# Identity matmuls into idle PSUM banks at barriers, turns of heads and attention starts of a hybrid decoder layer

**Trace summary.** How to read it: one execution, slowest core, us unless ns; L and a number is a source line. 1 busy time by engine, 2 the same in 40 slices (tenths; PEclk the granted TensorE clock), 3 DMA queues, 4 the chain that set the end, 5 groups by cost and what they waited for, 6 DMA issues and landing times.

```text
span 1247.7 us, 23057 instructions; the slowest of 8 cores (1242.6 to 1247.7 us)
## 1 busy us (share of the span) xinstructions
PE 1073.8 (86%) x6422; PEld 482.5 (39%) x6504; DVE 893.1 (72%) x1343; ACT 872.3 (70%) x1405; POOL 351.1 (28%) x633
## 2 busy tenths in 40 slices
PE   2878887999996978889897987778999978999998
PEld 1542333444442432222254544433433433444444
DVE  5768888999998757677747655629876556778743
ACT  3757886999996658899954755688999586443300
POOL 3353333344445751000034266600000100223300
PEclk9988998999997988999989998989999999999999
DMA  8512331144557610000034462130000311666896
GB/s 223 167 37 64 75 69 35 28 109 123 150 146 177 122 41 14 2 1 2 1 71 104 144 182 73 60 135 1 1 1 2 102 35 56 203 190 195 224 310 224
DMA packets 158090, 121.55 MB, mean 97 GB/s; under 512 B 36496, under 2 KB 131856, under 8 KB 157712
## 3 DMA queue, kind: packets, MB, share of 16 engines
q1 hardware_dynamic: 141552, 90.18, 27.5%
q10 hardware_dynamic: 16416, 29.89, 7.0%
HBM read 87.34 MB, written 28.31 MB: 93 GB/s over the span
## 4 chain that ended last, share of the span: by engine, by line
PE 56%; ACT 13%; issue 11%; DVE 10%; DMA 4%; POOL 2%; SPq 1%; PEldq 1%; ACTq 1%; DVEq 0%; PEld 0%; POOLq 0%
PE bank L325 34%; PE bank L1077 7%; PE bank L1091 3%; ACT sb_pT L1010 3%; PE bank L1100 3%; PE bank L1269 2%; ACT sb_keep L1010 2%; PE bank L1255 2%; DMA sb_stg<-w_in 2%; DVE sb_keep L1306 2%; ACT sb_keep L1353 2%; PE bank L1102 2%; POOL sb_wb L274 1%; SPq L295 1%; PE bank L741 1%
## 5 line engine op out<-in xcount | busy, mean ns | idle before, releaser
L325 PE MATMUL bank<-sb_wb,sb_hT 128*128 128x512 bf16 (+2 forms) x1003 | 197.3, 352 | 23.5 <-DVEq L80 7.8
L1407 DVE TENSOR_SCALAR_CACHE_REDUCE sb_keep<-sb_irow,sb_bmid 128x384 bf16<-128x384 f32 (+2 forms) x144 | 169.8, 1246 | 4.9 <-POOL sb_bmid L1370 3.5
L1010 ACT ACTIVATE sb_pT<-bank 128x1024 bf16<-128x1024 f32 (+3 forms) x176 | 151.9, 905 | 16.2 <-PE bank L1081 7.6
L1010 ACT ACTIVATE sb_keep<-bank 128x1024 bf16<-128x1024 f32 (+3 forms) x160 | 134.0, 919 | 13.7 <-PE bank L1077 12.2
L325 PEld LDWEIGHTS bank<-sb_wb,sb_hT 128*128 128x128 bf16 x1024 | 94.8, 102 | 112.6 <-issue 38.9
L1021 DVE TENSOR_TENSOR sb_keep<-sb_keep,sb_maskT 128x1024 bf16<-128x1024 bf16 (+3 forms) x160 | 97.0, 625 | 45.9 <-ACT sb_keep L1010 45.0
L274 POOL TENSOR_TENSOR sb_wb<-sb_stg,sb_gk 128x1024 bf16<-128x1024 f32 (+1 forms) x42 | 78.8, 1882 | 78.1 <-DMA sb_stg<-w_in 38.9
L1077 PE MATMUL bank<-sb_qbT,sb_kbT 96*128 96x512 bf16 (+3 forms) x320 | 87.4, 355 | 14.2 <-ACT sb_pT L1010 12.4
L274 POOL TENSOR_TENSOR sb_wg<-sb_stg,sb_gk 128x1024 bf16<-128x1024 f32 x9 | 17.5, 1947 | 280.7 <-DMA sb_stg<-w_in 178.2
L1289 ACT ACTIVATE sb_keep<-bank 128x1024 bf16<-128x1024 f32 (+3 forms) x86 | 76.8, 917 | 23.6 <-PE bank L1255 22.1
L325 PE MATMUL bank<-sb_yT,sb_wbn 128*128 128x512 bf16 x376 | 88.2, 379 | 0.8 <-PEq L80 0.4
(11 more groups left out here) (263 smaller groups left out, 2096.3 us busy)
## 6 DMA issues: line engine op xcount, KB each, us to landing
sb_stg<-w_in SPq DMA_DIRECT2D x57, 512.0 KB, 5.1
sb_keep<-x SPq DMA_DIRECT2D x16, 512.0 KB, 5.7
ga<-sb_maskT SPq DMA_DIRECT2D x32, 256.0 KB, 2.7
out<-sb_oo ACTq DMA_DIRECT2D x32, 256.0 KB, 5.4
sb_hg<-ga ACTq DMA_DIRECT2D x29, 256.0 KB, 4.1
sb_hr<-gb ACTq DMA_DIRECT2D x25, 256.0 KB, 4.3
sb_stg<-w_br SPq DMA_DIRECT2D x24, 256.0 KB, 4.4
sb_wb<-x SPq DMA_DIRECT2D x17, 256.0 KB, 7.3
```

The costliest lines, as they stand in the source:

```text
L325: inst = pe.matmul(ps_ap, lhsT=lhs_of(kc), rhs=rhs_of(kc), start=(kc == 0), stop=(kc == kch - 1))
L1010: act.activation(out=pT[n % NP][:, :, lo:hi], in_=pairs[n % 2][:, :, lo:hi], func=AF.Exp, scale=float(scale)).then_inc(at_p.s, 1)
L1407: dve.tensor_scalar(out=jv[r][:, 0:(i + 1) * 128], in0=row(i), scalar1=mid[:, c:c + 1], scalar2=0.0, op0=ALU.is_ge, op1=ALU.add, accum_out ...
```

**Timings so far.**

- time, median of 3 runs: 1254.33 us (1252.1 to 1255.6)
- time of the profiled execution: 1248.87 us
- span of its slowest core: 1247.7 us (cores 1242.6 to 1247.7)
- busy: PE, PEld: 1073.8 us (86%), 482.5 us (39%)
- busy: DVE, ACT, POOL: 893.1 us (72%), 872.3 us (70%), 351.1 us (28%)
- mean granted TensorE clock of that core: 0.957
- chain that ended last: PE 56%, ACT 13%, issue 11%, DVE 10%, DMA 4%

**Reference program.**

```python
h = rms_norm(x, g_norm)                                  # x (8, 2048, 1024)
q_a, k_a, v_a, q_i, k_i, w_i, z_a, c_q, c_kv, k_rope, z_b, q_m, z_m, gate_logits = split(h @ w_in)
# A: 8 heads of 64; an indexer picks the top 256 keys of each query
index = einsum('bhqs,bqh->bqs', relu(qi . ki) * 64**-0.5, w_i * 8**-0.5)   # causal
o_a = softmax(q_a . k_a over top_k(index, 256)) @ v_a    # q_a, k_a normed and partly rotated
# B: latent attention, 8 heads of 96 (64 + 32 rotary), values of 64, causal
q_b = rms_norm(rms_norm(c_q, g_cq) @ w_uq); k_nope, v_b = rms_norm(c_kv, g_ckv) @ w_ukv
o_b = softmax(q_b . rms_norm([k_nope, k_rope])) @ v_b
# M: 4 heads of 128 into 256 memory tokens
o_m = softmax(rms_norm(q_m) . k_m) @ v_m
ys = [o_a * silu(z_a), o_b * silu(z_b), o_m * silu(z_m)]
merged = sum_n sigmoid(gate_logits_n) * (ys[n] @ w_branch[n])
return x + merged @ w_out
```

**Modification.** A helper, pe_busy, issues matmuls of the identity with a part of hT into a bank that holds nothing needed; their results are never read. It is called between the drain and the waits of five barriers (13, 4, 12, 6 and 4 matmuls); ahead of the second pair of index keys (14 of 256 columns); in the heads of branch A ahead of the first projection that waits for the gates' banks (14), ahead of the first turn (24) and the last two (5 and 10); ahead of one turn of the latent stage (6); in the key heads at the second tile (4) and the query heads' last two turns (6 each); and in each of the first three steps of attention A (4 each) and B (3 each). Those without a width have 512 columns. Nothing else is changed but that the heads of branch A take one more wait, on the same semaphore at a lower count, ahead of the 14.

```diff
--- before.py
+++ after.py
@@ -75,12 +75,17 @@
 
         stage_end = sig("stage_end")
 
-        def barrier():
+        def barrier(meanwhile):
             for e in (pe, act, dve, pool, sp):
                 e.drain().then_inc(stage_end.s, 1)
             stage_end.b += 5
+            pe_busy(*meanwhile)
             for e in (pe, act, dve, pool, sp):
                 e.wait_ge(stage_end.s, stage_end.b)
+
+        def pe_busy(bank, count, width=512):
+            for _ in range(count):
+                pe.matmul(bank[:, 0:width], lhsT=identb[:, :], rhs=hT[:, 0, 0:width], start=True, stop=True, skip_group_check=True)
 
 
         def weave(parts):
@@ -103,13 +108,13 @@
                 yield key
                 next(gen)
 
-        def run(*stages):
+        def run(*stages, meanwhile=(None, 0)):
 
             for name in ("sp", "pool", "pe", "act", "dve"):
                 weave([(gens[name], lo, hi) for gens, leave, lo, hi in stages if name in gens])
             for gens, leave, lo, hi in stages:
                 leave()
-            barrier()
+            barrier(meanwhile)
 
 
         gk = sbt(es, "gk", [128, 27], F32)
@@ -514,6 +519,9 @@
                     yield t + 0.0
                     if t >= 1:
                         pe.wait_ge(kx_out.s, t)
+                    if t == 1:
+                        wait_hT(pe, 1)
+                        pe_busy(pairs[1][:, 0, :], 14, 256)
                     for a in range(2):
                         i = 2 * t + a
                         wait_hT(pe, i)
@@ -698,7 +706,7 @@
             return (ring(st, "lhhb", [128, 2, 512], BF16, 2), ring(st, "lhsq", [128, 2 * H, d], F32, 2),
                     ring(st, "lhss", [128, 2 * H], F32, 2), ring(st, "lhrs", [128, 2 * H], F32, 2), None, None, None)
 
-        def heads_stage(memory, items, X, srcT, H, d, rw, begun=0, square_after=None, out_after={}, turn_after=None):
+        def heads_stage(memory, items, X, srcT, H, d, rw, begun=0, square_after=None, out_after={}, turn_after=None, bank_out=None):
 
             N = 8 * len(items)
             hb, sq, ss, rs, rf, m1, m2 = memory
@@ -722,6 +730,8 @@
                         if t >= nx:
                             pe.wait_ge(lh_free.s, lo[lh_free] + t - nx + 1)
                         if t == begun and turn_after is not None:
+                            pe.wait_ge(bank_out[0], bank_out[1])
+                            pe_busy(pairs[2][:, 0, :], 14)
                             pe.wait_ge(turn_after[0], turn_after[1])
                         if t >= begun:
                             for a in range(2):
@@ -732,6 +742,11 @@
                             pe_weight_done(name)
                     u = t - 2
                     if 0 <= u < N:
+                        if turn_after is not None:
+                            if u == 0:
+                                pe_busy(pairs[2][:, 0, :], 24)
+                            elif u >= N - 2:
+                                pe_busy(X[(N - 3) % nx][:, 0, :], (5, 10)[u - N + 2])
                         pe.wait_ge(lh_free.s, lo[lh_free] + u + 1)
                         pe.wait_ge(done.s, lo[done] + u + 1)
                         if u >= 1:
@@ -943,7 +958,7 @@
         LAG = 3
         NP = 6
 
-        def attention_stage(st, steps, pe_score_pass, pe_value_pass, span_of, scale, mask_of, yTn, crossed=False, dve_inverse=lambda step: False, y_there=None, memory=None):
+        def attention_stage(st, steps, pe_score_pass, pe_value_pass, span_of, scale, mask_of, yTn, crossed=False, dve_inverse=lambda step: False, y_there=None, memory=None, begin_busy=0):
 
 
             if memory is None:
@@ -983,6 +998,8 @@
                 for n in range(N + LAG):
                     if n < N:
                         pe_scores(n)
+                    if n < LAG:
+                        pe_busy(pairs[3][:, 0, :], begin_busy)
                     if n >= LAG:
                         pe_values(n - LAG)
                     yield (n + 1) / L
@@ -1461,7 +1478,7 @@
             dve_mask_start()
             nothing = lambda: None
             run(part(({"pool": pool_signs(), "pe": pe_index(), "act": act_rows_then_deviation(), "dve": dve_index()}, nothing)),
-                part(load_stage(["va", "za"], [(win_d[0:1024, C_G + dc * 128:C_G + (dc + 1) * 128], 8, 128, gw[:, dc], GK_NORM, gate_w if dc == 7 else None, None) for dc in range(8)]), 0.1, 0.95))
+                part(load_stage(["va", "za"], [(win_d[0:1024, C_G + dc * 128:C_G + (dc + 1) * 128], 8, 128, gw[:, dc], GK_NORM, gate_w if dc == 7 else None, None) for dc in range(8)]), 0.1, 0.95), meanwhile=(banks[0], 13))
 
             irow_b = irow_all[:].bitcast(BF16)
             qaT = irow_b[:, 0:8192].rearrange("p (b t) -> p b t", b=4)
@@ -1493,12 +1510,13 @@
             run(part(({"act": act_search(), "pool": pool_search(), "dve": dve_search()}, nothing)),
                 part((plain, plain_leave)), *apart_z, part(ka_begin, None, None), part(ka_tables, None, None),
                 part(heads_stage(a_memory, [("ka", (CK, SK), kaT, GC_KA), ("qa", (CQ, SQ), qaT, GC_QA)], [pairs[0], pairs[1], pairs[3]], hT, 8, 64, 16, 2,
-                                 (ix_sel.s, sel_done(ROWS_TEMP)), {0: (ix_sel.s, sel_done(ROWS_KA)), 8: (ix_sel.s, 14)}, (vg_out.s, plain_out)), 2.0, 5.0),
+                                 (ix_sel.s, sel_done(ROWS_TEMP)), {0: (ix_sel.s, sel_done(ROWS_KA)), 8: (ix_sel.s, 14)}, (vg_out.s, plain_out), (vg_out.s, plain_out - 3)), 2.0, 5.0),
                 part(({"dve": dve_select([1.9] * 5 + [at(0.5)] * 2 + [at(1.5)] * 2 + [at(2.5)] * 2 + [at(3.5), at(4.5), at(5.5)])}, nothing), None, None),
                 part(({"sp": sp_turn_masks([1.9] * 4 + [1.95] * 6 + [2.05] * 4)}, nothing), None, None),
                 part(({"sp": placed(qa_load["sp"], (0.885, 0.905, 0.945, 0.965)), "pool": placed(qa_load["pool"], (0.925, 0.945, 0.98, 1.2))}, nothing), None, None),
                 part(half_tables_stage((at(4.5), at(5.5)), [(vg_out.s, plain_out)] + [(g_.s, plain_sent) for g_ in gate_spill], CQ, SQ, 0, 8, G_QNA), None, None),
-                part(({"sp": placed(cq_load[0]["sp"], (at(7.5), at(8.5), at(9.5))), "pool": placed(cq_load[0]["pool"], (at(9.5), at(11.5), at(13.5)))}, nothing), None, None))
+                part(({"sp": placed(cq_load[0]["sp"], (at(7.5), at(8.5), at(9.5))), "pool": placed(cq_load[0]["pool"], (at(9.5), at(11.5), at(13.5)))}, nothing), None, None),
+                meanwhile=(pairs[1][:, 0, :], 4))
 
             def mask_A(step):
                 c, b, j = step
@@ -1509,8 +1527,8 @@
             part_memory = ([keep[:, 512 * k:512 * k + 512].bitcast(BF16).rearrange("p (a t) -> p a t", a=2) for k in range(NP)],
                            [keep[:, 3072 + 512 * k:3584 + 512 * k] for k in range(2)], [keep[:, 4096 + 512 * k:4608 + 512 * k] for k in range(2)])
             run(part(attention_stage(None, pair_steps, pair_scores(lambda h: qaT[(h % 2) * 64:(h % 2) * 64 + 64, h // 2, :], lambda h: kaT[(h % 2) * 64:(h % 2) * 64 + 64, h // 2, :]),
-                                     pair_values(vau), causal_span, 64 ** -0.5, mask_A, yT[0], memory=part_memory)),
-                part(load_stage(["ckv"])))
+                                     pair_values(vau), causal_span, 64 ** -0.5, mask_A, yT[0], memory=part_memory, begin_busy=4)),
+                part(load_stage(["ckv"])), meanwhile=(banks[0], 12))
         es_mask.close()
         es_va.close()
 
@@ -1568,6 +1586,8 @@
                     u = t - 3
                     if 0 <= u < NT:
                         pe.wait_ge(cx_bf.s, u + 1)
+                        if u == 15:
+                            pe_busy(pairs[0][:, 1, :], 6)
                         if u >= 1 and u != 14:
                             pe.wait_ge(cx_out.s, min(u, 14))
                         for b in range(5):
@@ -1697,6 +1717,8 @@
                     if 0 <= u < NT:
                         pe.wait_ge(bh_free.s, lo[bh_free] + u + 1)
                         if not keys:
+                            if u >= 14:
+                                pe_busy(banks[1], 6)
                             pe.wait_ge(bh_rot.s, lo[bh_rot] + u + 1)
                         if u >= 1:
                             k = sum(evac_on_act(x) for x in range(u))
@@ -1709,6 +1731,8 @@
                         inst.then_inc(bh_tr.s, 1)
                     if 1 <= t < NT:
                         if keys:
+                            if t == 1:
+                                pe_busy(banks[1], 4)
                             pe.wait_ge(bh_v.s, lo[bh_v] + t)
                         elif t >= 2:
                             pe.wait_ge(bh_raw.s, lo[bh_raw] + t - 1)
@@ -2009,7 +2033,7 @@
                     run(part(tables_stage([(CB, SB, 8, 16, G_KNB)]), -2.0, -1.0), part(latent_stage(ps_, cqT, ckvT, krope, krss, CB, SB, krsq, kr_b)), part(ups_stage, 0.1, 1.0),
```

(6 more changed lines are left out.)

**Estimate beforehand.** The prediction took real matmuls at half clock behind TensorE's idle waits as the lost time. Its gains came to about 12 us, less a third for overrun and the search stage: 8 us, giving 1246 us, range 1239 to 1254.

**After the run.** Change in run time: -0.46%.

| | before | after |
|---|---|---|
| median time | 1254.33 us | 1247.63 us |
| ratio of the two | | 0.9954, 95% interval 0.9935 to 0.9974 |
| mean granted clock, mean of 8 cores | 0.962 | 0.983 |
| mean span of the 8 cores in the profiled execution | 1245.2 us | 1240.6 us |

The changed kernel is 0.46% faster by this ratio and 6.7 us or 0.53% by the medians; forecast was 0.66% (1246 us). One of the five executions of the changed kernel ran slow on one die (1375.67 us); it counts in the median and not in the ratio. The ratio is that of the means of the other executions, 1247.48 to 1253.26 us, with the profiled one of the kernel before (1248.87 us) among them, which brings it nearer to 1.

The account below looks back on a forecast made before the run.

Parts of the forecast that it names:

- Half clock and half speed: Behind TensorE's idle waits at barriers or turns: its clock has fallen to half, so the first real matmuls run at half speed.
- The search stage: Window behind the first lengthened barrier: 28 matmuls at clock 0.69, priced at 0.21 us each, 5.9 of 8 us; 2.1 us lost.
- The doubt that it might be lost: Long search stage: ScalarE (8.00) and VectorE (7.88) are as full as PE (7.95), so its 2 us may be lost.
- The latent stage: Start of the latent stage: 19 matmuls priced at 0.21 us each against 5.12 us busy; 1.1 us lost.
- a 5.0 us wait: Barrier behind the first attention: the 12 matmuls added there were to take 2.5 us of this wait.
- The second attention: Its beginning, at clock 0.72 with PE 7.06 and ScalarE 5.59 us busy: a gain of 1.5 us.
- The first attention: Its beginning, clock 0.50, PE 3.3 us busier than at full clock, ScalarE 6.35 us busy: 2.5 us over two windows.
- The heads of branch A: Three waits for GpSimd, 10.6 us together; a faster clock behind them gives perhaps 2 us.
- The 24: Matmuls added ahead of the first turn: they take 5.0 us of a wait of at most 5.6 us.
- The key heads: Start of the key heads: 17 matmuls priced at 0.21 us each against 6.50 us busy; 2.9 us lost.
- 12 us less a third: Whole kernel: gains of about 12 us, a third off for overrun and the full search stage, leaving 8 us.
- Slower by overrun: Clock falls anyway, added matmuls take 0.42 us each and overrun, nothing returned: about 1261 us; chance of slower 0.10.

**Why the prediction was right in sum and wrong in most of its terms.**

**The main cause.** Where TensorE had stood idle at a barrier its clock fell to the half level, and the stage behind began with real matmuls at half speed. At the barriers ahead of the search stage and ahead of the latent stage, the clock of each of the eight cores was at the half level for 3.4 to 6.8 us before. Matmuls of no use, run in the wait, keep it at 1.00 in every core. This pays where TensorE itself sets the pace behind the wait. These two barriers bring nearly all: with matmuls at them alone the kernel had a ratio of 0.9966 to the kernel before, where all places together had 0.9954, and all the other places without these two had 0.9998. That the clock does it and not some new order of instructions is shown by the kernel in which each added matmul was cut to 16 columns: ratio 1.0010, clock 0.68 behind the barrier, as slow as before.

**Half clock and half speed.** The prediction had the first real matmuls behind a wait run at half speed, and that was right. Behind the first of these barriers, in core 0, 14 real matmuls of 512 columns took 5.97 us before, 0.43 each, and 34 take 7.50 us now, 0.22 each. Of the kernel before:

```profile
207.37 5.97 PE L325 MATMUL bank<-sb_wb,sb_hT 128*128 128x512 bf16 x14 [3.96 <-DVEq L80]
```

The Trainium skill, "TensorE: Matmul & The Clock Gate", section "Wait — 56ns, not 53.3ns?", gives 426.7 and 215.7 ns for this size at the two levels, and the trace agrees.

**The search stage, forecast 2.1 us, gave 2.7.** The doubt that it might be lost, because ScalarE and VectorE are as full as TensorE later in the stage, did not come true. In the first window (208 to 216 us) ScalarE was busy for only 3.88 us before: it was waiting for TensorE's banks, so all three engines begin their full stretch earlier. Core 0 before, ScalarE:

```profile
210.66 0.60 ACT L887 ACTIVATE sb_qiT<-bank 128x512 bf16<-128x512 f32 x1 [1.73 <-PE bank L325]
213.65 0.60 ACT L887 ACTIVATE sb_qiT<-bank 128x512 bf16<-128x512 f32 x1 [2.39 <-PE bank L325]
```

This balanced stage passes on what its opening gains. From ScalarE's instruction 300 to 480 it takes 123.2 us before and 123.4 after. The size was short because the window from 208 us leaves out the first slow matmuls, from 207.37 us on: the 14 together lost 5.97 - 14 x 0.22 = 2.9 us.

**The latent stage, forecast 1.1 us, gave 2.6.** The wrong step was one of size: the 19 matmuls of the window from 624 to 632 us were priced at the 0.21 us of 512 columns, but they have 384 or fewer. At full clock they take 0.15 us (40 in 6.02 us), so 5.60 us of 19 should have been 2.8. The prediction also placed a 5.0 us wait at this barrier that belongs to another, the one between key heads and query heads; the wait here was 3.81 us and still held the 12 matmuls.

**The second attention, forecast 1.5 us, gave 2.1 in its opening and gave 0.8 back.** A later short fall of the clock comes 48 to 49 us behind the barrier in seven of the eight cores before, where the stretch takes 25.4 us. In four cores of the changed kernel it comes 55 to 56 us behind it, and the stretch takes 26.9. Core 0 after:

```profile
863.99 0.63 PE L1108 MATMUL bank<-sb_pT,sb_vbu 128*128 128x512 bf16 x1 [2.00 <-DVE sb_et L1059]
864.42 1.06 PE L1094 MATMUL bank<-sb_qbT,sb_kbT 96*128 96x512 bf16 x2
865.27 1.06 PE L1108 MATMUL bank<-sb_pT,sb_vbu 128*128 128x512 bf16 x2
866.12 1.06 PE L1094 MATMUL bank<-sb_qbT,sb_kbT 96*128 96x512 bf16 x2
...
867.88 0.59 PE L1108 MATMUL bank<-sb_pT,sb_vbu 128*128 128x512 bf16 x2
```

After 2.00 us of waiting for VectorE a pair of 512 columns takes 1.06 us, and 0.59 us from 867.88 on. What moves the fall by 7 us wasn't tested, and added work isn't needed for it: two of the 13 cores with the later place, over all profiled kernels, are of the one whose added matmuls had 16 columns. In all 13 the stretch takes 1.5 us more.

**The first attention, forecast 2.5 us, gave nothing.** The prediction took TensorE's 3.3 us of lost speed for time, with ScalarE's 6.35 busy us in the same row as a mere discount. ScalarE's exponentials set the pace there: TensorE waits for them in both kernels, 48 times and 18.8 us through this attention in core 0 before, 53 times and 18.9 us in core 1 after. In three cores of the kernel before whose clock was half through the beginning (for instance 457.6 to 467.9 us) the opening took 19.1 to 19.2 us; in the two cores of the changed kernel whose clock never fell in it, 19.2 and 19.4. The other six lost the clock later instead, 14 to 20 us into the opening, and took 19.7 to 21.8 us; the mean, 20.4 us, is no better than the 19.7 before.

**The heads of branch A, forecast 2 us, lost 0.6.** The prediction took the clock behind 10.6 us of waits for GpSimd to be worth something. TensorE waits there for a chain of the other engines, GpSimd last, that a faster clock doesn't shorten. Core 1, before:

```profile
388.42 5.30 PE L325 MATMUL bank<-sb_wb,sb_hT 128*128 128x512 bf16 x16 [4.44 <-ACT sb_maskT L894]
399.13 1.01 PE L741 MATMUL bank<-sb_identb,sb_irow 128*128 128x128 bf16 x8 [5.42 <-POOL sb_irow L811]
```

and after:

```profile
390.02 3.66 PE L330 MATMUL bank<-sb_wb,sb_hT 128*128 128x512 bf16 x16
393.52 5.34 PE L88 MATMUL bank<-sb_hT,sb_identb 128*128 128x512 bf16 x24
399.21 0.61 PE L756 MATMUL bank<-sb_identb,sb_irow 128*128 128x128 bf16 x8 [0.35 <-POOL sb_irow L826]
399.65 3.62 PE L330 MATMUL bank<-sb_wb,sb_hT 128*128 128x512 bf16 x16
405.27 0.61 PE L756 MATMUL bank<-sb_identb,sb_irow 128*128 128x128 bf16 x8 [2.00 <-ACT sb_irow L777]
```

The projections take 3.66 us in place of 5.30, and the first turn starts at 399.21 in place of 399.13 us, though the search stage's opening gained 2.7 us ahead of it; in the mean of eight cores it starts 0.5 us later than before, counted from within the search stage. The 24 fit their wait, as forecast. But then comes another wait, 2.00 us for ScalarE, and in three of eight cores the clock falls right behind it (at 402.7 us in core 4), when all the matmuls that were to prevent it are done. Core 4 after:

```profile
401.89 0.61 PE L756 MATMUL bank<-sb_identb,sb_irow 128*128 128x128 bf16 x8 [2.00 <-ACT sb_irow L777]
402.33 5.30 PE L330 MATMUL bank<-sb_wb,sb_hT 128*128 128x512 bf16 x16
```

These three cores take 12.5 us for a stretch of 10.9. With these matmuls taken out, and those of the first attention with them, the stretch was 11.0 us and the kernel as fast (ratio 0.9964).

**The key heads, forecast 2.9 us, gave about 0.5**, which is not to be told from nothing: over the latent stage's end and their own opening the mean went from 37.1 to 36.6 us, with single cores from 34.7 to 38.9, and the kernel whose added matmuls had 16 columns, where nothing holds the clock, shows 36.4 in the same stretch. The forecast had read one window, and the steps on either side of it took back what it gained: the opening's twelve steps went from 9.7 to 8.0 us, those ahead of them from 16.4 to 17.0 and those behind from 11.1 to 11.5. What links these steps wasn't tested.

**In sum** 12 us less a third was forecast, 6.7 us came in the medians. The three openings that counted were forecast at 4.7 us together and gave 7.4; the three that gave nothing lasting were forecast at 7.4. The third was taken off for overrun and for the search stage, and neither cost anything. The total was met because these errors cancel, which is luck. The 14 matmuls ahead of the index keys had no term in the forecast and gave nothing.

**Slower by overrun** was named as the way to the other side: a clock that falls all the same, added matmuls at 0.42 us each and waits overrun by them. It did not come. Most added matmuls of 512 columns ran at 0.21 to 0.23 us inside their waits; at most 14 in a core ran at half speed (in core 1 the 14 ahead of the projections took 4.87 us, 0.35 each). Its price of 1261 us was also below its own terms: 24 x 0.42 - 5.6 = 4.5 us and 5 more make about 1264.

**What to carry to other kernels.**

Count a low TensorE clock as lost time only where the engine behind it starves: look in the same window at the engine that consumes the banks. Where that one was half idle or more at the start of a stage (ScalarE 3.88 and 0.92 of 8 us) keeping the clock up in the wait paid in full, even ahead of a balanced stage; where it was the slow one, or TensorE waited for a chain, filling paid nothing. One window doesn't settle it: ScalarE was busy for 5.59 of 8 us where the second attention gained 2.1 us, and for 4.25 of 8 where the key heads gained nothing that lasted. Follow the stretch to its end. Here the waits were filled nearly up to the first real matmul; whether fewer would do wasn't tested. Price the real ones by their own width, and test with the same matmuls made narrow, which keeps all else in place.

**What the runs showed of the hardware.**

- The mean granted clock rose from 0.962 to 0.983. At half speed in what is missing, that is (0.983 - 0.962) x 2 x 1240 = 52 us less at the lower level in each core, for 4.6 us of mean span. The Trainium skill, "TensorE: Matmul & The Clock Gate", section "Terms", prices time at the lower level at time x (1 - K/N), with K/N one half; an estimate by it would be 26 us. The trace shows less than a fifth of that. What counts is where the time lies: matmuls at the two barriers alone took the mean clock to 0.967, about 14 us less at the lower level, and brought 5.0 us of mean span (1245.2 to 1240.2 us).
- With one fall of the clock removed another can come later: in the heads of branch A at 403 to 406 us (before at 396 to 403), in three of eight cores, and in the second attention at 55 us behind its barrier (before at 48), in four of eight, at 1.5 to 1.6 us each in the cores where it happens.
- At the beginning of the first attention 10 us at half clock cost nothing (19.1 to 19.2 us in three cores, beside 19.2 and 19.4 in two whose clock never fell); low time from 13.5 us on in the same stretch goes with a mean of 20.4 us, beside 19.4 without.
- Thirteen matmuls of 16 columns took 0.48 us in all and did not hold the clock (0.68 in the next window); thirteen of 512 did (1.00).
